# A decoder trunk on one core: layers written out, the prelude's modulation partly on TensorE, the next layer's modulation summed behind the attention, a bfloat16 turn in the experts, and the twofold batches apart

## The chip, the core and the metric

The kernel runs on 1 core of one Trainium2 chip. The metric is the device time of that core in microseconds for one launch, as the median of several runs. Times inside the kernel come from one profiled execution; the engines are called by the names of the profile: PE (TensorE), DVE (VectorE), ACT (ScalarE), POOL (GpSimd), SP (SyncE, which here only issues DMAs).

## The reference, cut to what matters

Two layers over 256 tokens of width 1024, all in float32. `c` is one conditioning vector, so the modulation (`shift`, `scale`, `gate`) is a product of one vector with a 1024 x 3072 matrix, twice per layer.

```python
for l in range(2):
    shift, scale, gate = split(silu(c) @ ada_mix_w[l] + ada_mix_b[l], 3)
    h = rmsnorm(x, norm_mix_g[l]) * (1 + scale) + shift
    x = x + gate * token_mixer(h)      # dilated attention | causal pooling | latent attention,
                                       # sigmoid gates, projection w_out
    shift, scale, gate = split(silu(c) @ ada_ffn_w[l] + ada_ffn_b[l], 3)
    h = rmsnorm(x, norm_ffn_g[l]) * (1 + scale) + shift
    x = x + gate * (shared_expert(h) + routed_experts(h))   # top 8 of 64 experts per token
return rmsnorm(x, final_g)
```

Each routed expert is `(silu(h @ w1) * (h @ w3)) @ w2` with 256 hidden columns, 3.15 MB of weights; all 64 experts of a layer are read.

## The kernel before

The program is written by hand, one instruction stream per engine, with semaphores; nothing is planned by a scheduler. It has a **prelude**, a loop `Fori(0, 2)` over the layers (L359) whose body is a **mixer block** and an **experts block**, and a final norm. Between blocks stands a barrier of all engines that also clears the semaphores.

Prelude (L191 to L293): SP loads `c`, `positions`, the 12.6 MB of `ada_mix_w[0]` in 16 pieces through a ring of eight slots, and `x` behind them. DVE adds every piece, weighted by `silu(c)`, into `ada_acc` (`ada_step`, L168; the shift and scale columns are read with a stride of eight), does the rotary angles after the second piece (L248) and small counts at the end. ACT does silu and sine, POOL the attention masks.

Mixer block (L395): PE sums `ada_acc` over the partitions with one-column matmuls (`sum_columns`, L810) and broadcasts the gate with two 512-column matmuls (`sum_gate`, L818); ACT and DVE do the norm (`norm_act` L315, `norm_dve` L324), DVE normalises (L347), PE transposes (`turn_pe`, L339), ACT applies scale and shift. Then PE runs the projections (`project`, L829) from a ring of two weight slots that SP fills, and the attention of 20 units, with the gates' projections between them. Meanwhile DVE sums `ada_ffn_w` of this layer before the attention and `ada_mix_w` of the next layer (in the last layer: of layer 0 again) during it; ACT issues these loads. PE sums `ada_ffn` ahead of the attention. The next layer's mix is summed at the start of the next mixer block, its gate after projection 1 (L879). Behind the attention come the softmax coefficients (DVE L757 to L783, with an Exp on ACT, L624), the transposes of y (L981), three branch products (L969; the pooling branch goes ahead, as it does not need y) and w_out (L1007). SP starts each mixer with ten small loads (L500), and ACT issues the first weight load.

Experts block (L1012): norm, router, top 8 and tables of work items are made on DVE and PE; each item is up to 64 (wide) or 32 (narrow) token slots of one expert. A batch has four items. Batch 0 has four fixed wide items; then come 6 narrow batches (wide and narrow items alternating), two adjoining *twofold* batches (four wide items on two experts each, for the four experts with most tokens), 8 narrow batches, and more if the counts ask for it (here none: 68 items per layer). SP refills a ring of four weight sets in this order (`refill_up`, `refill_down`, L1126 to L1135), each when the set's last product is done. Per item PE does `down`, a gather of the tokens of a later batch, `up` of the item after next, `turn` of the next item (L1636: two matmuls of 128x128 with 130 columns in float32r, which spread the slots' one-hot rows and weights over partitions, and two transposes), and `scatter` into four accumulators. At the end DVE multiplies by the gate and adds to `x` in eight steps (L1580, L1582).

The norms use ACT's Sqrt, whose table is loaded where the function is first needed.

Of the kernel before, what the change touches and what calls it, by code (L numbers as in the profile page):

```python
# [32 lines left out]
P = 128  # L33
D = 1024
# [32 lines left out]
FIRST_BATCHES, LAST_BATCHES = 6, 8  # L67
TWOFOLD = FIXED + BATCH_ITEMS * FIRST_BATCHES
TWOFOLD_SET = TWOFOLD
# [6 lines left out]
NO_ITEM = 1024.0  # L76
W_SLOTS = 2
ADA_SLOTS = 2
ADA0_SLOTS = 8
# [51 lines left out]
def hybrid_trunk(nc, t, out):  # L131
    stack = ExitStack()
    with stack:
# [20 lines left out]
        ada_acc = sb("ada_acc", [P, 3 * D])  # L154
# [4 lines left out]
        act_setup = sem("act_setup")  # L159
        dve_setup = sem("dve_setup")  # L160
        ada0_used = sem("ada0_used")
        ada0_loaded = [sem(f"ada0_loaded{i}") for i in range(ADA0_SLOTS)]

        def ada_source(w, n):

            return w.rearrange("(p k) n -> p k n", k=KD)[:, n // 2, 1536 * (n % 2):1536 * (n % 2 + 1)]

        def ada_step(dve, ring, n, loaded, used):  # L168

            k, half = (n // 2) % KD, n % 2  # L170
            slots = len(loaded)
            dve.wait_ge(loaded[n % slots], 16 * (n // slots + 1))
            columns = [ada_acc[:, D * part:D * (part + 1)].rearrange("p (k m) -> p k m", k=KD) for part in range(2)]
            w = ring[:, n % slots]
            if half == 0:
                pieces = ((columns[0], w[:, 0:D].rearrange("p (m k) -> p k m", k=KD)),
                          (columns[1][:, :, 0:P // 2], w[:, D:1536].rearrange("p (m k) -> p k m", k=KD)))
            else:
                pieces = ((columns[1][:, :, P // 2:P], w[:, 0:512].rearrange("p (m k) -> p k m", k=KD)),
                          (ada_acc[:, 2 * D:3 * D], w[:, 512:1536]))  # L180
            if k > 0:
                dve.wait_ge(used, 2 * (n - 1))
            for acc, part in pieces:
                if k == 0:
                    ins = dve.tensor_scalar(acc, part, silu_c[:, 0:1], None, ALU.mult)
                else:
                    ins = dve.scalar_tensor_tensor(acc, part, silu_c[:, k:k + 1], acc, ALU.mult, ALU.add)  # L187
                ins.then_inc(used, 1)


        with ExitStack() as scope, nc.Block() as block:  # L191
            diff = sb("diff", [P, TB, T], I32, scope)
            low = sb("low", [P, len(DILATIONS), TB, T], I32, scope)
            ok = sb("ok", [P, TB, T], F32, scope)
            tok = sb("tok", [P, 16], I32, scope)
            tokf = sb("tokf", [P, 16], F32, scope)
            pos_i = sb("pos_i", [P, TB], I32, scope)
            pos_f = sb("pos_f", [P, TB], F32, scope)
            ang = sb("ang", [P, TB, 2, ROPE // 2], F32, scope)
            turns = sb("turns", [P, TB, 2, ROPE // 2], F32, scope)  # L200
            c_col = sb("c_col", [P, KD], F32, scope)
            ada0_ring = sb("ada0_ring", [P, ADA0_SLOTS, 1536], F32, scope)

            @block.sync
            def _(sp):
                sp.dma_start(c_col[:], t["c"][0].rearrange("(p k) -> p k", k=KD)).then_inc(setup_dma, 16)
                sp.dma_start(pos_i[:], t["positions"][0].rearrange("(b p) -> p b", p=P),
                             allow_slow_non_contiguous=True).then_inc(setup_dma, 16)

                for n in range(2 * KD):  # L210
                    if n >= ADA0_SLOTS:
                        sp.wait_ge(ada0_used, 2 * (n - ADA0_SLOTS + 1))
                    sp.dma_start(ada0_ring[:, n % ADA0_SLOTS], ada_source(t["ada_mix_w"][0], n)
                                 ).then_inc(ada0_loaded[n % ADA0_SLOTS], 16)
                sp.dma_start(x[:], t["x"][0].rearrange("(b p) d -> p b d", p=P)).then_inc(setup_dma, 16)
                sp.wait_ge(setup_dma, 48)

            @block.gpsimd
            def _(pool):
                pool.memset(ident[:], 0.0).then_inc(pool_setup, 1)  # L220
                pool.memset(ones[:], 1.0).then_inc(pool_setup, 1)
                pool.iota(diff[:], [[P, TB], [-1, T]], base=0, channel_multiplier=1).then_inc(pool_setup, 1)
                pool.iota(tok[:], [[1, 16]], base=1, channel_multiplier=0).then_inc(pool_setup, 1)
                pool.wait_ge(pool_setup, 4)
                pool.affine_select(out=ident[:], in_=ident[:], compare_op=ALU.not_equal, fill=1.0, base=0,
                                   pattern=[[-1, P]], channel_multiplier=1).then_inc(pool_setup, 1)

                own = Count(pool, pool_setup)
                own.n = 5
                own.wait()  # L230
                pool.wait_ge(dve_setup, 1)
# [163 lines left out]
def mixer_block(nc, t, layer, g, sb, block):  # L395
# [91 lines left out]
    def _(sp):  # L487
# [13 lines left out]
        for n, (src, col, width) in enumerate(W_LOADS):  # L501
            if n == 0:
                continue
# [1361 lines left out]
```

## Time and profile before

| | us |
|---|---|
| median of 3 runs | 1862.67 (1858.57 to 1863.43) |
| profiled execution, its own time | 1864.14 |
| its span, first to last instruction | 1862.3 |
| PE busy | 1719.9 (92%) |
| DVE busy | 771.2 (41%) |
| ACT busy | 586.8 (32%) |
| POOL busy | 90.5 (5%) |
| mean granted clock of PE | 0.97 |
| DMA | 556.05 MB, mean 299 GB/s |

The profile gives each instruction's start, its duration, the idle time of its engine just before it and what ended that. A busy PE is not PE at its peak, since matmuls overlap and their ends are modelled; the start of the next instruction tells more than the end of one. A matmul in float32 has two records, one in float32r has one. Layer 0 runs from about 57 to 950 us, layer 1 from about 954 to 1850.

### The profile page before, as it was taken

How to read it: one execution, taken by the hardware profiler on the slowest of the kernel's cores; microseconds unless marked ns; L12 is line 12 of the kernel's file. 1: busy time of each engine (PE TensorE's matmuls, PEld its weight loads, DVE VectorE, ACT ScalarE, POOL GpSimd, SP SyncE). 2: the span in 40 equal slices, each digit the busy share in tenths (PEclk: the TensorE clock that was granted, in tenths of full speed). 3: DMA queues.
4: the chain of work that ended last, by engine and by line, in shares of the span. 5: the costliest groups of instructions: out<-in, count | busy, mean ns of one | idle time of the engine just before them, and what ended most of it. 6: DMA issues, size and time to landing. Idle time of an engine off the chain costs nothing. (4 is left out here: it accounts for less than half of the span.)

```text
span 1862.3 us, 31914 instructions
## 1 busy us (share of the span) xinstructions
PE 1719.9 (92%) x11272; PEld 1004.2 (54%) x11272; DVE 771.2 (41%) x1865; ACT 586.8 (32%) x1363; POOL 90.5 (5%) x187
## 2 busy tenths in 40 slices
PE   0799999879999999999969999997899999999995
PEld 0686555445555555555558755543645555555553
DVE  8463574343333333333326347642523333233333
ACT  0211322022444444444421132201244444344442
POOL 3000000000000000000000000000000000000000
PEclk9999999989999999999969989998899999999997
DMA  7666564246999978999947647521789999699994
GB/s 293 218 246 234 210 229 164 102 169 261 397 421 422 421 295 324 422 422 422 422 137 267 242 173 247 198 102 66 309 348 421 422 422 378 242 420 422 422 422 191
DMA packets 115165, 556.05 MB, mean 299 GB/s; under 512 B 13312, under 2 KB 18432, under 8 KB 65152
## 3 DMA queue, kind: packets, MB, share of 16 engines
q1 hardware_dynamic: 103776, 503.21, 67.5%
q10 hardware_dynamic: 11296, 51.65, 7.9%
q8 instruction: 52, 0.85, 0.2%
q14 instruction: 41, 0.34, 0.1%
HBM read 553.78 MB, written 1.05 MB: 298 GB/s over the span
## 5 line engine op out<-in xcount | busy, mean ns | idle before, releaser
L1601 PE MATMUL bank<-w,xg 128*64 128x512 f32 x1280 | 292.2, 598 | 0.0
L1617 PE MATMUL bank<-w,gT 128*64 128x512 f32 (+1 forms) x1536 | 216.7, 482 | 2.3 <-ACT gT L1286 1.3
L187 DVE SCALAR_TENSOR_TENSOR ada_acc<-ada_ring,silu_c,ada_acc 128x1024 f32<-128x1024 f32 (+1 forms) x140 | 188.9, 1404 | 46.6 <-DMA ada_ring<-in_ada_ffn_w 44.7
L1381 DVE TENSOR_REDUCE w_slot<-spread 128x1 f32<-128x4 f32 x136 | 21.4, 157 | 429.9 <-ACT spread L1284 429.9
L847 PE MATMUL bank<-wring,m_hT 128*128 128x512 f32 x448 | 199.4, 599 | 0.0
L1261 ACT ACTIVATE stage<-bank,mod_b,mod_a 128x256 f32 (+1 forms) x284 | 144.6, 561 | 91.9 <-PE bank L1665 90.7
L1601 PEld LDWEIGHTS bank<-w,xg 128*64 128x64 f32 x1280 | 85.0, 136 | 148.6 <-issue 137.6
L1284 ACT ACTIVATE spread<-bank 128x260 fp32r<-128x260 f32 x136 | 52.7, 387 | 336.6 <-PE bank L1648 336.6
L1665 PE MATMUL bank<-onehot,xn_hi 128*128 128x256 f32 x568 | 155.5, 307 | 1.7 <-DVE onehot L1392 1.7
L1665 PEld LDWEIGHTS bank<-onehot,xn_hi 128*128 128x128 f32 x568 | 107.0, 188 | 86.9 <-issue 84.7
L841 PE MATMUL bank<-m_hT,wring 128*128 128x256 f32 x672 | 147.4, 381 | 0.0
L1665 PE MATMUL bank<-onehot,xn_lo 128*128 128x256 f32 x568 | 140.7, 281 | 0.0
L841 PEld LDWEIGHTS bank<-m_hT,wring 128*128 128x128 f32 x672 | 128.8, 192 | 18.9 <-issue 1.3
L847 PEld LDWEIGHTS bank<-wring,m_hT 128*128 128x128 f32 x448 | 84.0, 191 | 99.7 <-issue 99.2
L1387 DVE SCALAR_TENSOR_TENSOR y_l<-bank,w_slot,y_h 128x512 fp32r<-128x512 f32 (+1 forms) x136 | 87.1, 641 | 91.1 <-ACT y_h L1293 86.6
L1223 POOL COPY xg<-stage 128x256 f32 (+3 forms) x136 | 71.7, 528 | 971.2 <-PE bank L1601 582.4
L1631 PE MATMUL bank<-y_h,spread 64*128 64x256 f32 (+1 forms) x1088 | 115.4, 316 | 2.2 <-DVE y_l L1387 2.2
L1359 DVE TENSOR_TENSOR up_sum<-bank,odd_half 64x512 f32<-64x512 f32 (+1 forms) x136 | 78.0, 573 | 82.4 <-ACT odd_half L1271 82.4
L1606 PE MATMUL bank<-w,xg 128*32 128x256 f32 x1792 | 108.6, 382 | 0.0
L1665 PEld LDWEIGHTS bank<-onehot,xn_lo 128*128 128x128 f32 x568 | 107.5, 189 | 0.1
L1617 PEld LDWEIGHTS bank<-w,gT 128*64 128x64 f32 (+1 forms) x1536 | 62.8, 121 | 79.2 <-issue 52.3
L1293 ACT ACTIVATE y_h<-bank,w_slot 128x512 fp32r<-128x512 f32 (+1 forms) x136 | 81.8, 601 | 65.0 <-PE bank L1617 63.7
(306 smaller groups left out, 1989.8 us busy)
## 6 DMA issues: line engine op xcount, KB each, us to landing
w<-in_exp_w SPq DMA_DIRECT2D x384, 1024.0 KB, 13.3
wring<-in_w_in SPq DMA_DIRECT2D x24, 2048.0 KB, 9.9
ada_ring<-in_ada_ffn_w ACTq DMA_DIRECT2D x32, 768.0 KB, 5.5
ada_ring<-in_ada_mix_w ACTq DMA_DIRECT2D x32, 768.0 KB, 4.3
ada_ring<-in_ada_mix_w SPq DMA_DIRECT2D x16, 768.0 KB, 7.0
wring<-in_w_out SPq DMA_DIRECT2D x4, 2048.0 KB, 8.1
w<-in_sh_w SPq DMA_DIRECT2D x6, 1024.0 KB, 8.7
wring<-in_w_ob SPq DMA_DIRECT2D x4, 1024.0 KB, 5.6
```

What stands on the lines that cost most here:

```text
L187: ins = dve.scalar_tensor_tensor(acc, part, silu_c[:, k:k + 1], acc, ALU.mult, ALU.add)
L841: mm = pe.matmul(ps[:, j * T:(j + 1) * T], w[:, k, col + P * j:col + P * (j + 1)], hT[:, k], start=(k == 0), stop=(k == KD - 1))
L847: mm = pe.matmul(ps[:, 0:width], hT[:, k, blk * P:(blk + 1) * P], w[:, k, col:col + width], start=(k == 0), stop=(k == KD - 1))
L1261: ins = act.activation(to[:, k], at[:, j * 256:(j + 1) * 256].rearrange("p (a s) -> p a s", a=1), ACT.Identity, bias=g["mod_b"][:, 1, k:k ...
L1293: act.activation(y_h[:, 0:cols], y_bank[:, 0:cols], ACT.Copy, scale=w_slot[:, i.parity:i.parity + 1]).then_inc(S["y_hi"], 1)
L1359: dve.tensor_tensor(up_sum[:, 0:cols], up_bank[i.parity][0:WIDE, 0:cols], odd_half[:, 0:cols], ALU.add).then_inc(S["added"], 1)
L1387: dve.scalar_tensor_tensor(y_l[:, 0:cols], y_bank[:, 0:cols], w_slot[:, i.parity:i.parity + 1], y_h[:, 0:cols].bitcast(F32), ALU.mult, ALU ...
L1601: mm = pe.matmul(up_bank[i.parity][odd * WIDE:(odd + 1) * WIDE, :], xg[:, i.parity, k], w13[:, i.slot, :, k], start=first, stop=last)
L1606: mm = pe.matmul(up_bank[i.parity][rows, 0:FF], xg[:, i.parity, k, 0:NARROW], w13[:, i.slot, m, k], start=first, stop=last)
L1617: mm = pe.matmul(y_bank[part * w:(part + 1) * w, 0:cols], gT[:, i.parity, j * w:(j + 1) * w], w2[:, i.slot, j, cols * part:cols * (part + ...
L1631: mm = pe.matmul(acc[q][:, blk * 256:(blk + 1) * 256], spread[rows, i.parity, blk, 0:P], y[rows, 256 * n:256 * (n + 1)], start=False, stop ...
L1665: mm = pe.matmul(to[:, 256 * j:256 * (j + 1)], xs[:, blk, k], onehot[:, blk], start=(blk == 0 and xs is xn_hi), stop=(blk == TB - 1 and xs ...
```

## The change

- **Layers written out.** The loop over the layers becomes Python's; `layer` is a constant in each block.
- **Prelude.** All of `ada_mix_w[0]` has room, in 8 chunks of 128 x 3072; `x` is loaded after the second. DVE adds only shift and scale, 2048 columns a chunk in natural order, and reorders in the last chunk; the gate is summed on PE by 16 matmuls with silu(c) repeated over 128 columns as weights. The norm of layer 0, the column sums and `mod_a`, `mod_b` are done in the prelude. ACT issues 18 small column loads for both layers ahead of silu.
- **Next layer's modulation.** In layer 0, PE sums columns and gate of `ada_mix[1]` right behind the last gate projection, and DVE takes them ahead of the softmax coefficients; the pooling branch of the second product waits for the gate's taking, as it needs the bank. In the last layer the loads and sums of the unused modulation go.
- **First loads of the mixer.** No small loads; SP issues weight load 0; `pool_w` lies in `scaled`.
- **Sqrt.** A small Sqrt at the end of each mixer and experts block on ACT.
- **Turn.** `rep_hot`, `ident_w` and the items' weights become bfloat16; a weight is split in three pieces (131 columns).
- **Twofold batches apart.** Runs of 5, 5 and 4 narrow batches with one twofold batch between them; the refills follow.
- **Tail of the experts.** DVE makes four products, POOL adds three quarters of them to `x`, DVE one.

The diff, cut to its core:

```diff
-FIRST_BATCHES, LAST_BATCHES = 6, 8
-TWOFOLD = FIXED + BATCH_ITEMS * FIRST_BATCHES
-TWOFOLD_SET = TWOFOLD
+RUNS = (5, 5, 4)
+TWOFOLD = (FIXED + BATCH_ITEMS * RUNS[0], FIXED + BATCH_ITEMS * (RUNS[0] + RUNS[1] + 1))
+TWOFOLD_SET = (TWOFOLD[0], TWOFOLD[1] - 2)
...
+                w = t["ada_mix_w"][0].rearrange("(p k) n -> p k n", k=KD)
+                for k in range(KD):
+                    if k == 2:
+                        sp.dma_start(x[:], t["x"][0].rearrange("(b p) d -> p b d", p=P)).then_inc(x_in, 16)
+                    sp.dma_start(ada0_w[:, k], w[:, k]).then_inc(ada0_loaded[k], 16)
...
+            @block.tensor
+            def _(pe):
+                pe.wait_ge(silu_made, 1)
+                for k in range(KD):
+                    pe.wait_ge(ada0_loaded[k], 16)
+                    for half in range(2):
+                        at = 2 * D + 512 * half
+                        mm = pe.matmul(bank[half][:], silu_rep[:, k], ada0_w[:, k, at:at + 512], start=(k == 0),
+                                       stop=(k == KD - 1))
+                mm.then_inc(gate0_summed, 1)
+                pe.wait_ge(ada0_added, KD + 1)
+                for part in range(2):
+                    for k in range(KD):
+                        mm = pe.matmul(bank[2][:, part * KD + k:part * KD + k + 1], ada0_cols[:, part, k], ones[:, 0:1],
+                                       start=True, stop=True)
+                mm.then_inc(ada0_summed, 1)
...
                 act.wait_ge(setup_dma, 32)
                 act.activation(silu_c[:], c_col[:], ACT.Silu).then_inc(act_setup, 1)
                 act.wait_ge(dve_setup, 2)
                 act.activation(cos_sin[:], ang[:], ACT.Sin).then_inc(act_setup, 1)
+                act.wait_ge(x_in, 16)
+                norm_act(act, Count(act, S["act_own"]), squares[:])
...
-                for n in range(2 * KD):
-                    ada_step(dve, ada0_ring, n, ada0_loaded, ada0_used)
-                    if n == 1:
-                        angles(dve, own)
+                dve.tensor_copy(silu_rep[:], silu_c[:, :, None].to_broadcast([P, KD, P])).then_inc(silu_made, 1)
+                angles(dve, own)
...
+                for k in range(KD):
+                    dve.wait_ge(ada0_loaded[k], 16)
+                    w = ada0_w[:, k, 0:2 * D]
...
+                        dve.scalar_tensor_tensor(ada0_acc[:], w, silu_c[:, k:k + 1], ada0_acc[:], ALU.mult, ALU.add
+                                                 ).then_inc(ada0_added, 1)
...
-        with nc.Fori(0, DEPTH) as layer:
+        for layer in range(DEPTH):
...
+        act.activation(small[:, 10:11], ones[:, 0:1], ACT.Sqrt).then_inc(S["act_own"], 1)
...
-            if u < 2 * KD:
+            if more and u < 2 * KD:
                 ada_steps(2 * KD + u, 2 * KD + u + 1)
+        if more:
+            take_columns(bank[6], layer + 1, 0, 2)
+            take_gate(1)
         dve.wait_ge(S["o_taken"], len(UNITS))
...
         for n in range(len(first)):
             project(n)
-            if n == 1:
-                sum_gate(0)
...
         project(len(projections) - 1)
-        branch(1, 1)
-        pe.wait_ge(S["proj_taken"], len(projections))
-        branch(0, 1)
+        if more:
+            pe.wait_ge(S["ada_used"], 8 * KD)
+            pe.wait_ge(S["pt_taken"], len(UNITS))
+            sum_columns(bank[6])
+            sum_gate()
+            pe.wait_ge(S["proj_taken"], len(projections))
+            branch(0, 1)
+            pe.wait_ge(S["ada_bcast"], 2)
+            branch(1, 1)
...
-    rep_hot = sb("rep_hot", [P, 2, TB, P], F32R)
-    ident_w = sb("ident_w", [P, 2, TB, P + 2], F32R)
+    rep_hot = sb("rep_hot", [P, 2, TB, P], BF16)
+    ident_w = sb("ident_w", [P, 2, TB, P + 3], BF16)
...
+        def refill(n):
+            refill_up(n + 5, (n + 1) % RING, last_item(n + 1))
+            refill_down(n + 4, n % RING, last_item(n))
...
+        for q in range(3):
+            cut = slice(256 * q, 256 * (q + 1))
+            pool.wait_ge(S["gated"], q + 1)
+            pool.tensor_tensor(x[:, :, cut], x[:, :, cut], scaled[q], ALU.add).then_inc(S["pool_own"], 1)
...
-            own.step(dve.tensor_tensor(part, acc[q][:].rearrange("p (b n) -> p b n", b=TB),
-                                       gate_ffn[:, None, cut].to_broadcast([P, TB, 256]), ALU.mult))
-            own.step(dve.tensor_tensor(x[:, :, cut], x[:, :, cut], part, ALU.add))
+            dve.tensor_tensor(scaled[q], acc[q][:].rearrange("p (b n) -> p b n", b=TB),
+                              gate_ffn[:, None, cut].to_broadcast([P, TB, 256]), ALU.mult
+                              ).then_inc(S["gated"], 1)
```

## Rows read from the trace of the kernel before

**Rows 1.** The page, part 1: busy us, share of span, instructions per engine.
```profile
PE 1719.9 (92%) x11272; PEld 1004.2 (54%) x11272; DVE 771.2 (41%) x1865; ACT 586.8 (32%) x1363; POOL 90.5 (5%) x187
```

**Rows 2.** Timeline, prelude: start, duration (us), engine, line, operation, tiles; idle before.
```profile
6.43 4.21 DVE L185 TENSOR_SCALAR ada_acc<-ada_ring,silu_c 128x1024 f32<-128x1024 f32 x4 [3.27 <-DMA ada_ring<-in_ada_mix_w]
...
17.66 36.72 DVE L187 SCALAR_TENSOR_TENSOR ada_acc<-ada_ring,silu_c,ada_acc 128x1024 f32<-128x1024 f32 x28
...
54.94 0.55 DVE L291 RECIPROCAL rcount<-rcount 128x64 f32<-128x64 f32 x1
...
62.27 2.23 DVE L347 TENSOR_SCALAR xn_o<-x,small 128x1024 f32<-128x1024 f32 x2
...
75.09 3.55 PE L821 MATMUL bank<-ada_acc,ones 128*128 128x512 f32 x4
```

**Rows 3.** Timeline, ends of blocks and norms of layer 0, start of layer 1.
```profile
395.23 0.69 DVE L806 TENSOR_TENSOR x<-x,scaled 128x512 f32<-128x512 f32 x1
...
397.34 1.06 ACT L318 ACTIVATE stage<-x 128x1024 f32<-128x1024 f32 x1 [32.43 <-PEq L362]
...
399.78 1.28 ACT L322 ACT_TABLE_LOAD   x1
...
399.95 0.17 DVE L328 RECIPROCAL small<-small 128x2 f32<-128x2 f32 x1
...
943.39 0.69 DVE L1580 TENSOR_TENSOR shared_g<-bank,gate_ffn 128x512 f32<-128x512 f32 x1 [1.43 <-PEq L1773]
...
948.47 0.69 DVE L1582 TENSOR_TENSOR x<-x,shared_g 128x512 f32<-128x512 f32 x1
...
956.05 1.06 ACT L318 ACTIVATE att<-x 128x1024 f32<-128x1024 f32 x1 [14.60 <-issue]
...
974.78 1.96 PE L821 MATMUL bank<-ada_acc,ones 128*128 128x512 f32 x4
```

**Rows 4.** Timeline, end of layer 0's attention, PE and DVE.
```profile
318.83 7.03 PE L969 MATMUL bank<-wring,uT 128*128 128x512 f32 x16
...
319.77 0.17 DVE L767 TENSOR_TENSOR fac<-fac,den 128x12 f32<-128x12 f32 x1 [5.79 <-ACT fac L624]
...
327.18 1.53 PE L981 MATMUL bank<-ident,q_y 128*128 128x128 f32 x12 [1.31 <-DVE q_y L783]
```

**Rows 5.** Windows: length; busy PE, PEld, DVE, ACT, POOL; clock, DMA, GB/s.
```profile
690.00:710.00 20.00, 20.00 (x122) 9.30 (x118) 5.66 (x15) 6.95 (x15) 1.46 (x3) 1.00 0.40 159
...
910.00:930.00 20.00, 19.95 (x184) 10.84 (x186) 6.28 (x17) 7.89 (x19) 1.02 (x2) 1.00 1.01 422
...
930.00:945.00 15.00, 10.51 (x116) 5.58 (x104) 5.22 (x13) 3.72 (x10) 0.00 (x0) 0.78 0.14 56
```

**Rows 6.** Timeline of PE, a wide and a narrow item of layer 0.
```profile
502.66 1.93 PE L1606 MATMUL bank<-w,xg 128*32 128x256 f32 x32
...
504.52 0.44 PE L1645 MATMUL bank<-ident_w,rep_hot 128*128 128x130 f32 x2
...
504.89 0.45 PE L1648 MATMUL bank<-ident,g_sb 64*128 64x64 f32 x2
...
516.59 1.93 PE L1606 MATMUL bank<-w,xg 128*32 128x256 f32 x32
```

**Rows 7.** By tile silu_c: count, ns min/median/max, first/last start, forms.
```profile
L187 DVE SCALAR_TENSOR_TENSOR ada_acc<-ada_ring,silu_c,ada_acc x140: 1121/1208/2089, 17.7 to 1187.3; 128x1024 f32<-128x1024 f32 x70, 128x512 f32<-128x512 f32 x70
```

**Rows 8.** Windows, the stretch of the ten small loads, columns as in Rows 5.
```profile
60.00:64.00 4.00, 3.61 (x17) 3.52 (x17) 2.63 (x8) 1.43 (x2) 0.00 (x0) 1.00 0.76 111
```

**Rows 9.** Timeline of PE, small matmuls with 128x128 weights in float32.
```profile
56.65 6.96 PE L814 MATMUL bank<-ones,ada_acc 128*128 128x1 f32 x32 [56.65 <-PEq L293]
...
71.50 3.78 PE L853 MATMUL bank<-wring,m_hT 128*128 128x32 f32 x32
...
194.35 3.71 PE L814 MATMUL bank<-ones,ada_acc 128*128 128x1 f32 x32
```

**Rows 10.** Timeline of POOL, a two-step scalar operation in the prelude.
```profile
4.07 1.93 POOL L234 TENSOR_SCALAR ok<-ok 128x512 f32<-128x512 f32 x1
```

More of the change, by code:

```diff
@@ L159, in hybrid_trunk @@
         act_setup = sem("act_setup")
+        cols_in = sem("cols_in")
         dve_setup = sem("dve_setup")
[L161 to L188, printed above, removed]
@@ L595, in _ @@
             ins.then_inc(S["mixed_taken"], 1)
-        for n in range(2 * KD, 2 * KD + ADA_SLOTS):
+        for n in range(2 * KD, 2 * KD + ADA_SLOTS if more else 0):
             load_ada(n)
@@ L610, in _ @@
                 ins.then_inc(S["p_ready"], 1)
-            if 1 <= u and u + 1 < 2 * KD:
+            if more and 1 <= u and u + 1 < 2 * KD:
                 load_ada(2 * KD + u + 1)
@@ L1187, in _ @@
+        refill_down(n + 4, done % RING, n + shift)
     @block.gpsimd
@@ L1338, in _ @@
         batch(whole.first, whole.narrow(0))
-        with act.Fori(0, FIRST_BATCHES - 1) as b:
-            batch(whole.narrow(0, b), whole.narrow(1, b))
-        batch(whole.narrow(FIRST_BATCHES - 1), whole.twofold(0))
-        batch(whole.twofold(0), whole.twofold(1))
-        batch(whole.twofold(1), whole.narrow(FIRST_BATCHES))
+        m = 0
+        for n, run in enumerate(RUNS[:-1]):
+            with act.Fori(0, run - 1) as b:
+                batch(whole.narrow(m, b), whole.narrow(m + 1, b))
+            m += run
+            batch(whole.narrow(m - 1), whole.twofold(n))
+            batch(whole.twofold(n), whole.narrow(m))
         act.wait_ge(S["extra_in"], 1)
         batches = more_batches(act)
-        with act.Fori(0, batches + (LAST_BATCHES - 1)) as b:
-            batch(whole.narrow(FIRST_BATCHES, b), whole.narrow(FIRST_BATCHES + 1, b))
-        batch(whole.narrow(FIRST_BATCHES, act.snap(batches + (LAST_BATCHES - 1))), None, gathers=False)
+        with act.Fori(0, batches + (RUNS[-1] - 1)) as b:
+            batch(whole.narrow(m, b), whole.narrow(m + 1, b))
+        batch(whole.narrow(m, act.snap(batches + (RUNS[-1] - 1))), None, gathers=False)
+        act.activation(small[:, 10:11], ones[:, 0:1], ACT.Sqrt).then_inc(S["act_own"], 1)
     @block.vector
@@ L1564, in _ @@
         batch(whole.first, whole.narrow(0))
[L1565 to L1569 removed]
+        m = 0
+        for n, run in enumerate(RUNS[:-1]):
+            with dve.Fori(0, run - 1) as b:
+                batch(whole.narrow(m, b), whole.narrow(m + 1, b))
+            m += run
+            batch(whole.narrow(m - 1), whole.twofold(n))
+            batch(whole.twofold(n), whole.narrow(m))
         dve.wait_ge(own.sem, own.n)
         batches = more_batches(dve)
[L1572 to L1574 removed]
+        with dve.Fori(0, batches + (RUNS[-1] - 1)) as b:
+            batch(whole.narrow(m, b), whole.narrow(m + 1, b))
+        batch(whole.narrow(m, dve.snap(batches + (RUNS[-1] - 1))), None, gathers=False)
         dve.wait_ge(S["acc_ready"], 1)
```

529 lines of the change are left out of this document (295 added, 234 removed).

## The prediction

> **What bounds the kernel now.** I read the page first [rows 1]: TensorE (PE) is busy 92% of the span, no other engine half of it, so a term counts only where PE stands still or where PE itself loses work. The chain that ended last reaches back only through the final norm, so I went to the timeline of PE alone and marked every place where it is idle. There are few: the prelude and the first norm, 64 us [rows 2], each later norm and the gap between the layers [rows 3], and 1.3 us at the end of each attention [rows 4]. Projections, attention and experts run on PE without a gap. Second, by windows, the weight stream: in the experts it stands at 422 GB/s, as fast as it ever goes, except for a dip about the two adjoining twofold batches [rows 5]. So the experts are near two limits at once: a wide and a narrow item take PE 13.93 us (502.66 to 516.59) [rows 6], and their two sets, 6.29 MB, take the stream 14.9 us at 422 GB/s. The stream falls behind by 1 us a pair and lives on the ring's lead; the view of PE's waits in the experts names no weight, only DVE and ACT, 4 us in all.
>
> **The change, part by part.** The sum is made against the profiled execution, 1864.14 us with a span of 1862.3; the median of the three runs is 1.47 lower, and I take that off at the end.
>
> 1. Prelude. Now VectorE (DVE) sums the modulation in 28 steps that run without a pause to 54.4 [rows 2]; DVE, not the loads, is last. After, DVE adds 2048 columns per chunk, without the gate, in natural order. The row of this instruction spans 1.12 us (512 strided, or 1024 dense) to 2.09 (1024 strided) [rows 7], so a dense 2048 takes about 2.2, seven of them 15.4. The loads then end last. The first 0.79 MB was in use at 6.43 [rows 2]; the other 11.8 MB of weights and x (1.05 MB, now ahead of six chunks) need 12.84 MB / 422 GB/s = 30.4 us, so 36.9. The 18 small column loads, now on ACT's queue, take a share of the same engines: in the window where ten of them ran, the DMA share was 0.76 at 111 GB/s, a quarter of the full rate [rows 8], so half of 4 us went to them and other slow pieces; for two layers 0 to 4 us, I take 2. The last chunk is there at 38.9. Behind it: two DVE adds of 1024 (1.12 to 2.09 each; 3.2), 32 PE records of one column (3.71 in the attention, 6.96 at the start [rows 9]; 5.3), three small DVE steps (0.5) and the barrier (54.94 + 0.55 to 56.65, 1.2 [rows 2, 9]): normalising starts at 49.1 instead of 62.27, **-13.2** (44.5 to 53.8, so -17.8 to -8.5). The gate's 16 matmuls on PE lie under the loads (0.89 a record, 32 records, 28 us), the norm's squares and Sqrt table too; if PE falls behind, the last chunk's two, 3.6 us, come on top. The 18 issues stand ahead of silu on ACT, and silu ahead of everything on DVE: the angles (10.64 to 17.66, 7.0 [rows 2]), the counts and 15.4 of adds must fit before 38.9, which leaves silu until about 13; at 0.6 each the issues end at 11.6. Then the gate sum of layer 0 leaves PE, 3.55 [rows 2]; the same four records took 1.96 in layer 1 [rows 3], so what slowed it may only move on to the projection behind: -1.8 to -3.5, I take **-2.6**.
>
> 2. Next layer's modulation behind the attention of layer 0. Behind the last gate projection PE gets 32 column records (3.71 [rows 9]) and four gate records (3.55 [rows 2]). Who waits: DVE. Its in-order stream now holds the two takings ahead of the softmax coefficients; the gate's adds (two of 512 columns at 0.69 [rows 3], 1.3 in a row) need PE's last record. Before, the coefficient chain ran from 319.77, when ACT had taken the last projection (it ends at 318.8), to PE's next start at 327.18 [rows 4]; the ten small first steps (0.17 each [rows 3], 1.6) had been done during the projection. After: 318.8 + 3.6 + 3.5 + 0.1 + 1.3 = 327.3, the first steps 1.6 more, then the same 7.4: PE goes on at 336.4 instead of 327.18: **+9.2**. PE's two branch parts (7.03) end at 333.1 and are hidden. With the gate records at 1.96, +7.6; with another hop, +10.2. Only layer 0 pays.
>
> 3. bfloat16 turn. Two fp32r matmuls of 130 columns take 0.37 us of PE per item now (504.52 to 504.89) [rows 6]; the two transposes behind them are left. No bf16 matmul is in the trace. One end: the 32-column records with the same 128x128 weights, 3.78 / 32 = 0.118 each [rows 9], so 0.24 for two and 0.13 saved. Other end: half of that, as the operand has half the bytes: 0.25 saved. I take 0.21, nearer to the second because the column work also drops. 68 items x 2 layers = 136: **-28.6** (-17.7 to -34). Everything behind the turn (ACT's copies, the scatter) hangs on the transposes' end and shifts with it. The Trainium skill (TensorE: Matmul & The Clock Gate, "Back-to-back issue gap") gives about 81 ns per pair of weight load and matmul at 128 columns, sustained; no run here shows it yet. By that, two cost 0.16, 0.21 is saved and the term is -28.
>
> 4. Twofold batches apart. Nothing by itself: PE waits for no weight now. It is the cover for part 3. PE's pair falls to 13.5, the stream stays at 14.9, the lag grows by 2.8 us per batch. In runs of 6 and 8 that is 17 and 22 us, more than the lead of some 13 us (three items' time, 21, less one set's load, 7.5); in runs of 5, 5 and 4 it stays near it, the wide items at the edges give back some, and each twofold batch (33 us of PE for two sets, 14.9 of stream) makes it up. So I cost it at nothing; with the cover gone, part 3 loses up to half.
>
> 5. Layers written out. From DVE's last add (948.47 + 0.69) to ACT's first square (956.05) lie 6.9 us; at the mixer's end, without a loop's edge, 1.4 (395.92 to 397.34) [rows 3]: **-5.5** (-3.5 to -6; the low end if the new code has to be fetched). Layer 1's gate sum leaves PE's path, **-2.0**; the column sums there at its start lay under the norm. The ten small loads ahead of SP's weights go too, hidden before.
>
> 6. Sqrt's table. The load (399.78, 1.28 us) is ahead of Sqrt in the norm, and the reciprocal that Sqrt needs is done at 400.12 [rows 3]; loaded one stage earlier, under PE's last matmuls, that saves 0.85 at four norms: **-3.4** (0 if each stage reloads; -5.1 at most).
>
> 7. Tail of the experts. Eight DVE steps from 943.39 to 949.16 [rows 3] become four, with three adds on GpSimd (POOL), each behind its product. An add on POOL is not in the trace: from DVE's 0.69 to the 1.93 of POOL's two-step scalar operation on the same shape [rows 10]; I take 1.35: 944.1 + 3 x 1.35 = 948.2, -1.0 per layer, **-2.0** (-4.4 to +3). The Trainium skill says that this speaks against the move: GPSIMD Engine Reference, "Elementwise - side-by-side cycle accounting", has POOL's add 1.96 times as slow as DVE's; 0.69 x 1.96 is 1.35, three in a row still end 1 us earlier, by that page too.
>
> 8. Free: 12.6 MB and 32 adds fewer in layer 1's attention (PE sets its pace), the third weight piece and the reordered tables (under PE's gathers; 1.3 us per layer without), three more iotas.
>
> Sum: -13.2 - 2.6 + 9.2 - 28.6 - 5.5 - 2.0 - 3.4 - 2.0 = -48.1: 1816 in that execution, **1815** for the median.
>
> **Rivals.** (a) The turn gives nothing: PE meets the weights. For it: 422 GB/s in the window up to 930 [rows 5], 12 us before PE's last item ends. Against: the lag worked out in 4. Price 28.6: 1843. (b) The sums of part 2 are hidden, if DVE takes them late; the order in the code speaks against it. 1806. (c) Slower than before: the refills after each twofold batch wait, in SP's order, for the second use of a set; the dip that cost nothing (690 to 710 at 159 GB/s [rows 5]) then comes twice, the stream's end moves from 932 (the last window moves 0.8 MB, 2 us [rows 5]) by up to 22 us per layer, and PE waits for it. With part 3 void and 44 us more, 1888. It decides for slower if the last weight lands more than 20 us later in the layer than now (then the saving outside the experts, 19.5 us, is eaten twice over); the lead speaks against it.
>
> **How the numbers follow.** Forecast 0.80, (a) 0.11, (b) 0.05, (c) 0.04. The bounds of all terms together reach from -66 to -21, 1797 to 1842; all at one end is unlikely, and (a) lies at the upper end: 1799 to 1841. Same means within 0.3% (5.6 us), about what a measurement of this kernel can tell from no change. Faster 0.95: forecast, (a), (b) and a little less; same 0.02; slower 0.03, from (c).
>
> **What would show it.** Normalising starts near 49, not before 44 or after 54. In layer 0 PE idles about 3 us ahead of the y transposes and DVE's gate adds stand ahead of the coefficients; in layer 1 not. The pair of items falls from 13.93 to about 13.5, with no PE wait for weights. The stream dips twice, shorter. From DVE's or POOL's last add to the first square of layer 1 about 1.5 us. No table load between square and Sqrt. Wrong if the pair stays at 13.9 (a), if y's transposes follow the branches without a gap (b), or if PE waits for weights behind a twofold batch (c).

## The result, and the profile after

The changed kernel takes **1850.69 us** (median of four runs, 1848.40 to 1851.83) against 1862.10 for the kernel before in the same comparison (1858.57 to 1863.43): a ratio of 0.994 with a 95% interval of 0.9923 to 0.9957. It is faster, by 0.6% or 11 us and not by 48; the forecast of 1815 and its range, 1799 to 1841, lie below the measured time. The profiled execution took 1850.04 us with a span of 1847.9, 14.4 less than the span of before.

I read it as before: the page first, then the timelines stage by stage, each start subtracted from the one of before. The page's first part answers to [rows 1]: TensorE (PE) lost 9 us of work, VectorE (DVE) 60, and little else stands in it.

```profile
PE 1710.7 (93%) x11300; PEld 985.1 (53%) x11300; DVE 710.7 (38%) x1817; ACT 588.9 (32%) x1367; POOL 98.0 (5%) x199
```

The stages, start to start, in the two profiled executions (us):

| Stretch | before | after | difference |
|---|---|---|---|
| start to layer 0's normalising | 62.27 | 77.45 | +15.18 |
| to U's projection | 16.20 | 12.79 | -3.41 |
| to the transposes of y | 248.71 | 255.75 | +7.04 |
| to the first square of the experts | 70.16 | 72.45 | +2.29 |
| to normalising | 4.76 | 3.84 | -0.92 |
| to the first down projection of the items | 58.29 | 59.63 | +1.34 |
| to the tail of the experts | 483.00 | 473.10 | -9.90 |
| to layer 1's first square | 12.66 | 6.21 | -6.45 |
| layer 1: to normalising | 4.76 | 3.84 | -0.92 |
| to U's projection | 15.77 | 12.78 | -2.99 |
| to the transposes of y | 251.25 | 248.31 | -2.94 |
| to the experts' square, then normalising | 75.18 | 74.03 | -1.15 |
| to the first down projection | 58.39 | 58.94 | +0.55 |
| to the tail | 482.89 | 473.12 | -9.77 |
| to the final square | 7.62 | 6.18 | -1.44 |
| to the end | 10.39 | 9.48 | -0.91 |

The differences add up to the 14.4 of the spans. The first row is the surprise: 13 less was forecast, 15 more came. The timeline of the prelude, which answers to [rows 2] (start, duration, engine, line, operation; idle before it):

```profile
5.19 0.58 ACTq L323 DMA_DIRECT2D cols<-in_ckv_norm_g  x1
5.80 10.61 ACTq L323 DMA_DIRECT2D cols<-in_norm_mix_g  x1
...
36.05 2.85 ACTq L323 DMA_DIRECT2D cols<-in_ckv_norm_g  x1
40.23 0.21 ACT L326 ACTIVATE silu_c<-c_col 128x8 f32<-128x8 f32 x1
40.47 0.69 DVE L367 COPY silu_rep<-silu_c 128x1024 f32<-128x1024 f32 x1 [37.31 <-ACT silu_c L326]
...
49.78 14.64 DVE L382 SCALAR_TENSOR_TENSOR ada_acc<-ada_w,silu_c,ada_acc 128x2048 f32<-128x2048 f32 x6
...
64.53 3.75 DVE L387 SCALAR_TENSOR_TENSOR ada_cols<-ada_w,silu_c,ada_acc 128x1024 f32<-128x1024 f32 x2
68.33 6.99 PE L283 MATMUL bank<-ones,ada_cols 128*128 128x1 f32 x32 [11.01 <-DVE ada_cols L387]
...
77.45 2.19 DVE L224 TENSOR_SCALAR xn_o<-x,small 128x1024 f32<-128x1024 f32 x2 [1.58 <-PEq L403]
```

And the windows over the same stretch, columns as in [rows 5]:

```profile
30.00:35.00 5.00, 0.00 (x0) 0.00 (x0) 0.00 (x0) 0.00 (x0) 0.00 (x0) 1.00 1.02 420
35.00:40.00 5.00, 0.00 (x0) 0.00 (x0) 0.00 (x0) 1.06 (x1) 0.00 (x0) 1.00 0.83 239
```

The weights flow at 420 GB/s and are in by about 39 us; the forecast had 38.9. But nothing uses them: ScalarE (ACT) issues its column loads up to 38.90 and computes silu only then, at 40.23 (a table load of 1.28 us lies between), and DVE, which needs silu, is idle until 40.47. All of the sums come behind the loads instead of beside them. ACT's queue took nine loads at 0.4 to 0.7 us each, to 5.77; the tenth held the engine for 10.61 us.

In the kernel before, SP had issued ten such loads from 56.75 to 61.9 us, one every 0.5 to 0.6 us, and they landed sooner. The first row shows two of those issues; the other two give the median time from issue to landing (the last number, us) of the same kind of load, before and after:

```profile
59.56 0.86 SPq L500 DMA_DIRECT2D cols<-in_ada_mix_b  x2
```

```profile
cols<-in_ada_mix_b SPq DMA_DIRECT2D x4, 4.0 KB, 3.1
```

```profile
cols<-in_ada_mix_b ACTq DMA_DIRECT2D x4, 4.0 KB, 13.5
```

The end of layer 0's attention answers to [rows 4]:

```profile
330.20 3.63 PE L879 MATMUL bank<-ones,ada_acc 128*128 128x1 f32 x32
333.69 1.96 PE L886 MATMUL bank<-ada_acc,ones 128*128 128x512 f32 x4
335.69 1.29 DVE L715 TENSOR_TENSOR gate_mix<-bank,gate_mix 128x512 f32<-128x512 f32 x2 [1.39 <-PE bank L886]
...
338.58 0.17 DVE L832 TENSOR_TENSOR fac<-fac,den 128x12 f32<-128x12 f32 x1
...
345.99 2.82 PE L1054 MATMUL bank<-ident,q_y 128*128 128x128 f32 x12 [3.47 <-DVE q_y L848]
```

PE has the sums of the next layer, 5.6 us, between the last gate projection and the branches, DVE has the gate's adds (335.69) ahead of the coefficients (338.58), and PE idles 3.47 us ahead of y's transposes, where it idled 1.31. The transposes then take 2.82 us, 1.53 before: in 346 to 350 the granted clock is 0.59.

A wide and a narrow item answer to [rows 6]:

```profile
523.40 1.93 PE L1701 MATMUL bank<-w,xg 128*32 128x256 f32 x32
525.26 0.29 PE L1740 MATMUL bank<-ident_w,rep_hot 128*128 128x131 bf16 x2
525.48 0.45 PE L1743 MATMUL bank<-ident,g_sb 64*128 64x64 f32 x2
...
537.04 1.93 PE L1701 MATMUL bank<-w,xg 128*32 128x256 f32 x32
```

The pair takes 13.64 us (13.93 before), the turn's two matmuls 0.22 (525.26 to 525.48) where they took 0.37. PE's waits in the experts name no weight.

The edge between the layers and the norm behind it answer to [rows 3]:

```profile
955.01 0.69 DVE L1673 TENSOR_TENSOR shared_g<-bank,gate_ffn 128x512 f32<-128x512 f32 x1 [1.43 <-PEq L1870]
955.79 1.27 POOL L1336 TENSOR_TENSOR x<-x,shared_g 128x512 f32<-128x512 f32 x1 [22.60 <-DVE shared_g L1673]
...
957.53 1.29 DVE L1677 TENSOR_TENSOR x<-x,xg 128x512 f32<-128x512 f32 x1
958.23 1.71 POOL L1336 TENSOR_TENSOR x<-x,xg 128x512 f32<-128x512 f32 x1
961.22 1.06 ACT L195 ACTIVATE att<-x 128x1024 f32<-128x1024 f32 x1 [6.64 <-PEq L413]
...
964.03 0.20 ACT L199 ACTIVATE small<-small 128x2 f32<-128x2 f32 x1 [0.48 <-DVE small L205]
...
965.06 2.19 DVE L224 TENSOR_SCALAR xn_o<-x,small 128x1024 f32<-128x1024 f32 x2
```

From the last add (959.94) to the first square are 1.3 us, 6.9 before; no table load stands between square and Sqrt.

### The profile page after: what moved, and what is told of

It reads as the page before. It is cut to its first block and busy times, and to the rows that moved or that the text cites. A ratio compares the mean times of both kernels' runs of the same rounds, so it can differ in the third digit from the quotient of the medians.

```text
span 1847.9 us, 31402 instructions
## 1 busy us (share of the span) xinstructions
PE 1710.7 (93%) x11300; PEld 985.1 (53%) x11300; DVE 710.7 (38%) x1817; ACT 588.9 (32%) x1367; POOL 98.0 (5%) x199
## 5 line engine op out<-in xcount | busy, mean ns | idle before, releaser
L1469 DVE TENSOR_REDUCE w_slot<-spread 128x1 f32<-128x6 f32 x136 | 21.7, 160 | 410.3 <-ACT spread L1368 410.3
L1368 ACT ACTIVATE spread<-bank 128x262 fp32r<-128x262 f32 x136 | 53.1, 391 | 317.5 <-PE bank L1743 317.5
L525 DVE SCALAR_TENSOR_TENSOR ada_acc<-ada_ring,silu_c,ada_acc 128x1024 f32<-128x1024 f32 (+1 forms) x84 | 114.1, 1409 | 47.7 <-DMA ada_ring<-in_ada_ffn_w 44.1
L1301 POOL COPY xg<-stage 128x256 f32 (+2 forms) x136 | 71.7, 528 | 952.1 <-PE bank L1696 570.1
```

## The experiments

Each run is the changed kernel with the edit that is shown, measured beside the kernel before. In these comparisons the median of the kernel before lay between 1862.1 and 1865.1, so a few us between the medians of two runs from different comparisons say little, and the rows of the traces decide. The theory after reading the trace: the prelude's loads on ACT's queue hold silu, and this alone took 27 us of the forecast gain; the turn gives 0.15 per item and not 0.21. The rivals stand in the expectations.

**silu ahead of the column loads.**

```diff
 @block.scalar
 def _(act):
+    act.wait_ge(setup_dma, 32)
+    act.activation(silu_c[:], c_col[:], ACT.Silu).then_inc(act_setup, 1)
     for layer in range(DEPTH):
         ...
                 act.dma_start(cols[:, layer, ...], src, ...)
-    act.wait_ge(setup_dma, 32)
-    act.activation(silu_c[:], c_col[:], ACT.Silu).then_inc(act_setup, 1)
```

> The changed kernel with one edit: ScalarE computes silu(c) before it issues the 18 small column loads. Theory A (the loads hold up silu, and silu holds up every sum): in the changed kernel silu ran at 40.23 us though c had long landed, the weights had all landed by about 41 us, and the eight multiply-adds then ran one behind the other to 68.3. With silu at about 3.4 us the adds follow the weights; after the last weights come 3.75 us of the last two adds, 3.6 to 7.0 of the records, 0.5 and 1.6, so normalising starts at 50 to 54 us in place of 77.45, and the time is 1823 to 1828 us. Theory B (the column loads themselves land last and the prelude waits for them, or the adds are the bound): normalising stays at 70 or later and the time at 1844 to 1851.

Measured: **1824.3 us** (1822.9 to 1826.8), ratio to before 0.979 (0.977 to 0.982), a span of 1820.8. Its timeline of the prelude:

```profile
3.34 0.21 ACT L313 ACTIVATE silu_c<-c_col 128x8 f32<-128x8 f32 x1 [1.27 <-DMA pos_i<-in_positions]
...
10.52 17.29 ACTq L325 DMA_DIRECT2D cols<-in_norm_mix_g  x1
...
37.72 3.84 DVE L387 SCALAR_TENSOR_TENSOR ada_cols<-ada_w,silu_c,ada_acc 128x1024 f32<-128x1024 f32 x2 [1.44 <-DMA ada_w<-in_ada_mix_w]
...
41.62 6.40 PE L283 MATMUL bank<-ones,ada_cols 128*128 128x1 f32 x32 [1.89 <-DVE ada_cols L387]
...
50.15 2.19 DVE L224 TENSOR_SCALAR xn_o<-x,small 128x1024 f32<-128x1024 f32 x2 [1.58 <-PEq L403]
```

Normalising starts at 50.15 in place of 77.45: 27.3 us, and the span is 27.1 shorter. Theory A holds. The loads stand in the queue as long as before (the eighth holds ACT for 2.98 us, the tenth now for 17.29, the last to 39.2), and no sum waits for them: the last DVE adds follow the last weights at 37.72.

**Nine loads ahead of silu, nine behind the sine.**

```diff
-    for layer in range(DEPTH):
+    def load_columns(layer):
         ...
+    load_columns(0)
     act.wait_ge(setup_dma, 32)
     act.activation(silu_c[:], c_col[:], ACT.Silu).then_inc(act_setup, 1)
     ...
     act.activation(cos_sin[:], ang[:], ACT.Sin).then_inc(act_setup, 1)
+    load_columns(1)
     act.wait_ge(x_in, 16)
```

> The changed kernel with ScalarE's nine column loads of layer 0 left ahead of silu and the nine of layer 1 put behind the sine. Theory A1 (ScalarE's DMA queue takes the first nine at 0.4 to 0.6 us each, and only the later ones wait while the weights flow, as the tenth's 10.61 us shows): silu at 6 to 8 us, normalising within 2 us of the run with silu first, time 1823 to 1830 us. Theory A2 (each load ahead of silu costs its share, 38.9 us for 18 or 2.2 each): silu at about 20 us, the angles to 27, the adds back to back to 47.5, normalising at about 58, time 1830 to 1834.

Measured: **1823.8 us** (1821.6 to 1827.2), ratio 0.979 (0.976 to 0.982). Its timeline:

```profile
5.52 0.55 ACTq L323 DMA_DIRECT2D cols<-in_ckv_norm_g  x1
7.39 0.21 ACT L328 ACTIVATE silu_c<-c_col 128x8 f32<-128x8 f32 x1
...
16.74 6.58 ACTq L323 DMA_DIRECT2D cols<-in_ada_mix_b  x2
...
50.21 2.19 DVE L224 TENSOR_SCALAR xn_o<-x,small 128x1024 f32<-128x1024 f32 x2 [1.61 <-PEq L406]
```

Nine loads cost 5.3 us of issuing and no time at the end: silu at 7.39, normalising at 50.21, as with silu first. So it is not each load that has a price of 2 us: here, as in the changed kernel, the first nine were taken in some 5 us, and those behind them were held while the weights flowed. In all three runs the last issue ends at about the same time (38.9, 39.2 and 38.9 us), shortly behind the last weights, wherever the loads began. Theory A1 holds, A2 falls. Three things differ from the ten quick loads of the kernel before: their number, the weight stream beside them and the engine that issues them; no run takes one of them away alone.

**DVE's takes behind the coefficients.**

```diff
-        if more:
-            take_columns(bank[6], layer + 1, 0, 2)
-            take_gate(1)
         dve.wait_ge(S["o_taken"], len(UNITS))
         ...
             dve.tensor_tensor(ya, ya, heads_o[:, qb, 8:12], ALU.add).then_inc(S["y_ready"], 1)
+        if more:
+            take_columns(bank[6], layer + 1, 0, 2)
+            take_gate(1, (0, 7))
```

(PE's gate sums go to banks 0 and 7, and PE waits for the take behind y's transposes.)

> The changed kernel with only VectorE's order changed: it takes the next layer's modulation after y's coefficients (the gate's sums lie in two other banks for that), and TensorE's sums stay where they are. Theory A (the step as it was forecast: VectorE's takes ahead of the coefficients make the 9.2 us): about 9 us less, 1842 us. Theory B (TensorE's 5.6 us of sums lie on the path by themselves, VectorE's order costs only the added wait ahead of y's transposes, 3.47 against 1.31 us, and their lower clock, 2.82 against 1.53): 3.5 to 5 us less, 1846 to 1847.

Measured: **1846.1 us** (1842.0 to 1848.6), ratio 0.990 (0.987 to 0.993), a span of 1845.2. PE's rows, and the windows of the same stretch:

```profile
333.04 4.01 PE L879 MATMUL bank<-ones,ada_acc 128*128 128x1 f32 x32
336.91 3.76 PE L886 MATMUL bank<-ada_acc,ones 128*128 128x512 f32 x4
340.46 8.27 PE L1031 MATMUL bank<-wring,uT 128*128 128x512 f32 x16
348.57 1.47 PE L1055 MATMUL bank<-ident,q_y 128*128 128x128 f32 x12
```

```profile
333.00:337.00 4.00, 4.00 (x34) 3.96 (x32) 2.82 (x11) 0.80 (x3) 0.00 (x0) 0.89 0.63 205
337.00:341.00 4.00, 4.00 (x6) 1.74 (x6) 3.73 (x14) 0.00 (x0) 0.00 (x0) 0.50 1.05 393
341.00:345.00 4.00, 4.00 (x8) 1.62 (x7) 1.84 (x6) 0.00 (x0) 0.00 (x0) 0.76 0.16 59
```

PE's wait for y is gone, and the sums stay on its path: nearer to B (3.5 to 5 less) than to A's 9. The times of this run and of the changed kernel overlap in their ranges, so it is the rows that decide. From DVE's taking of layer 0's own gate (its adds out of PE's banks, ahead of the attention) to the experts' first square are 203.4 us in place of 205.5: 2.2 less, even below B. The rows also show what took part of it back: PE was busy without a pause, yet behind the 32 one-column records the granted clock is 0.50 (1.2 GHz of the two levels), the gate's records take 3.76 us in place of 1.96 and the branches 8.27 in place of 7.03.

**PE's sums in a gap of PE.**

```diff
         project(len(projections) - 1)
-        if more:
-            ... sum_columns(bank[6]); sum_gate() ...
         branch(1, 1)
         ...
+        if more:
+            pe.wait_ge(S["branch_taken"], 3)
+            sum_columns(bank[2])
+            sum_gate(0)
         pe.wait_ge(S["mix_ready"], 1)
```

(DVE takes them behind the mix, from banks 2, 0 and 1.)

> The changed kernel with TensorE's sums of the next layer's modulation moved from ahead of y's transposes to behind the last branch, where TensorE waits 3.67 us for the mix, and VectorE's takes behind the mix. Theory A (what the part costs layer 0 is TensorE's own 5.6 us of sums plus 2.2 us of added waiting and a lower clock after it, 9.3 us from U's projection to the end of the mixer): all of it goes but the 1.9 us that the sums exceed the 3.67 us gap by, so 7 to 8 us less, 1843 us (1841 to 1846). Theory B (the cost is elsewhere in that stretch, in the loads or VectorE's adds behind the attention): no change, 1849 to 1852.

Measured: **1839.3 us** (1833.6 to 1843.5), ratio 0.986 (0.983 to 0.989); the profiled execution has a span of 1841.4, 6.5 less than the changed kernel's at nearly the same mean clock (0.968 and 0.967). PE's rows:

```profile
341.15 1.53 PE L1043 MATMUL bank<-ident,q_y 128*128 128x128 f32 x12 [1.31 <-DVE q_y L845]
...
371.04 4.74 PE L879 MATMUL bank<-ones,ada_acc 128*128 128x1 f32 x32
375.64 3.76 PE L886 MATMUL bank<-ada_acc,ones 128*128 128x512 f32 x4
```

From the taking of layer 0's own gate to the experts' first square are 198.0 us in place of 205.5: 7.5 less, theory A's 7 to 8. The rest of the median's 11.4 goes with the clock: two of the four executions had a mean granted clock of 0.975 and 0.976 and were 4.5 to 10 us shorter than the two at 0.968. The sums themselves take longer here, 4.74 and 3.76 us at a granted clock of 0.79 and 0.50 (371 to 375, 375 to 379).

**The turn in fp32r again.**

```diff
-    rep_hot = sb("rep_hot", [P, 2, TB, P], BF16)
-    ident_w = sb("ident_w", [P, 2, TB, P + 3], BF16)
+    rep_hot = sb("rep_hot", [P, 2, TB, P], F32R)
+    ident_w = sb("ident_w", [P, 2, TB, P + 2], F32R)
     ...
-    item_w = sb("item_w", [P, TB, ITEMS, 3], BF16)
+    item_w = sb("item_w", [P, TB, ITEMS, 2], F32R)
```

> The changed kernel with the turn back in fp32r (two weight parts and 130 columns, as before the change). Theory A (the bfloat16 turn saves what its rows show: its two matmuls start 0.22 us apart from what follows against 0.37, so 0.15 per item, and 136 items): 20 us more, 1868 to 1873 us. Theory B (the forecast's 0.21 per item, the rest of it lost again elsewhere): 28 us more, 1878 us. Theory C (TensorE was held by something else in the experts, the turn gives nothing): 1849 to 1852 us.

Measured: **1870.9 us** (1867.6 to 1874.4), 20.3 more than the changed kernel, ratio to before 1.0035 (1.0023 to 1.0048). From the first down projection to the tail the experts take 482.7 and 482.8 us in the two layers, in place of 473.1: 19.3 more in all. Theory A holds. Without the bfloat16 turn the change as a whole is 0.35% slower than the kernel before. PE's rows:

```profile
498.49 0.44 PE L1737 MATMUL bank<-ident_w,rep_hot 128*128 128x130 f32 x2
498.86 0.33 PE L1740 MATMUL bank<-ident,g_sb 64*128 64x64 f32 x1
```

**Each matmul of the turn cut in two; each issued twice.**

```diff
-                pe.matmul(spread_psum[:, blk], rep_hot[...], ident_w[:, i.parity, blk], ...)
+                for part in (slice(0, 66), slice(66, P + 3)):     # the cut turn
+                    pe.matmul(spread_psum[:, blk, part], rep_hot[...], ident_w[:, i.parity, blk, part], ...)
+                for _ in range(2):                                # the doubled turn
+                    pe.matmul(spread_psum[:, blk], rep_hot[...], ident_w[:, i.parity, blk], ...)
```

> The changed kernel with each bfloat16 matmul of the turn cut in two, 66 and 65 columns in place of 131, so four matmuls per item in place of two, each with its weight load; the columns are the same in all. Theory A (a matmul with its weight load has a price of its own of about 0.11 us here, however few its columns: the reason why the turn came to 0.22 us and not to the forecast's 0.16): 0.22 us more per item, 136 items, 30 us more, 1880 us. Theory B (the columns set the 0.11 us): no change, 1849 to 1853 us. Theory C (load of 0.097 us in the trace and columns one behind the other): in between, about 1864 us.

> The changed kernel with each of the turn's two bfloat16 matmuls issued twice, with the same result: four matmuls of 131 columns per item. The cut turn showed that four of 66 cost what two of 131 do, so the number of matmuls has no price. Theory A (the columns are the price, 131 in 0.11 us): 0.22 us more per item, 136 items, 30 us more, 1880 us. Theory B (half of the 0.22 us is a fixed price of going from the up projection's matmuls to the turn's, and the 262 columns take the other half): 0.11 more per item, 15 us more, 1866 us. Theory C (all of it is fixed): no change, 1851 us.

Measured: cut **1851.4 us** (1849.1 to 1856.4), ratio 0.994 (0.992 to 0.996), no change; doubled **1865.1 us** (1858.7 to 1868.0), ratio 1.001 (0.999 to 1.002), 14.5 more. The turn of a wide item, of the cut and then of the doubled kernel:

```profile
503.96 0.30 PE L1741 MATMUL bank<-ident_w,rep_hot 128*128 128x66 bf16 x4
504.19 0.33 PE L1744 MATMUL bank<-ident,g_sb 64*128 64x64 f32 x1
```

```profile
501.22 0.40 PE L1741 MATMUL bank<-ident_w,rep_hot 128*128 128x131 bf16 x4
501.55 0.33 PE L1744 MATMUL bank<-ident,g_sb 64*128 64x64 f32 x1
```

Four matmuls of 66 columns take 0.23 us (503.96 to 504.19), two of 131 take 0.22, four of 131 take 0.33 (501.22 to 501.55). So the columns have a price, 262 more for 0.11, or 0.055 for a matmul of 131; the matmul as such has none beyond 0.01; and the other 0.11 of the 0.22 is there once per turn, however it is cut. Theory B of the doubled turn holds; over both item loops it is 12.3 us more, 0.09 per item. What that fixed part is (the step from the up projection's float32 matmuls, or the one to the transposes) was not told apart.

**The operand's rows 132 elements apart.**

```diff
-    ident_w = sb("ident_w", [P, 2, TB, P + 3], BF16)
+    ident_w = sb("ident_w", [P, 2, TB, P + 4], BF16)
```

> The changed kernel with the rows of the turn's bfloat16 operand 132 elements apart in place of 131; the matmuls still read 131. Theory A (rows at an odd multiple of two bytes slow the reads, so that 131 columns take 0.11 us): the turn takes less than 0.22 us, up to 0.1 less per item, 1837 to 1847 us. Theory B (the row's place is of no matter): no change, 1849 to 1853 us.

Measured: **1854.5 us** (1847.9 to 1856.7), ratio 0.995 (0.993 to 0.997): nothing is gained, theory B. The median is 1.5 us above B's range, but the item loops take 473.1 us in both layers, as in the changed kernel.

**The twofold batches side by side again.**

```diff
-RUNS = (5, 5, 4)
+RUNS = (6, 0, 8)
         ...
-            batch(whole.twofold(n), whole.narrow(m))
+        batch(whole.twofold(0), whole.twofold(1))
+        batch(whole.twofold(1), whole.narrow(m))
```

> The changed kernel with the two twofold batches one behind the other again (six narrow batches, two twofold, eight narrow). Theory A (with the quicker turn TensorE overtakes the weights behind two twofold batches in a row, by the forecast's count of the stream against the items, at 0.15 us saved per item): TensorE waits 1 to 2 us for weights in each layer behind the second twofold batch, 1852 to 1855 us. Theory B (the order is of no matter, the lead covers it): no wait for weights, 1849 to 1852 us.

Measured: **1857.5 us** (1853.2 to 1864.3), 6.8 more than the changed kernel, ratio 0.997 (0.996 to 0.999). PE's waits for weights on the wide up projections, in both layers (engine, line, what it waited for: total us, times, longest), and the two waits of layer 0 in the timeline, the second on a narrow one:

```profile
PE bank L1696 <- DMA w<-in_exp_w: 4.1, 3, 2.3
```

```profile
937.72 3.65 PE L1696 MATMUL bank<-w,xg 128*64 128x512 f32 x16 [1.44 <-DMA w<-in_exp_w]
945.18 1.93 PE L1701 MATMUL bank<-w,xg 128*32 128x256 f32 x32 [1.08 <-DMA w<-in_exp_w]
```

PE now waits for weights, 2.5 us in layer 0 and 2.7 in layer 1, and the item loops are 3.2 and 3.4 us longer. Theory A holds, at somewhat more than its size, and the place is not right behind the twofold batches but at the layer's last items, when the lag has eaten the lead. Apart, the batches give nothing by themselves; with the quicker turn they keep the weights ahead.

**Both edits that gave time.** silu ahead of the loads, and the next layer's sums in PE's gap:

> The changed kernel with both edits that gave time: silu ahead of the column loads, and the next layer's sums on TensorE in the gap behind the last branch. Theory A (the two are in stages that don't touch, 26.4 and 11.4 us by their runs): 1813 us (1811 to 1818). Theory B (an earlier start makes a later stage wait, for the ring's weights of layer 0 or the experts' first weights): 1820 or more.

Measured: **1810.9 us** (1805.3 to 1817.8), ratio to before 0.973 (0.970 to 0.975). It beats both kernels. The median lies just below theory A's range, and the gains add: the profiled execution of the changed kernel, 1850.0 at a mean clock of 0.967, less 27.1 and 6.5 by the two spans is 1816.4, and the two executions of this run at 0.967 and 0.968 took 1817.8 and 1816.4; the others had a higher clock. Normalising starts at 48.32 and no later stage waits for it, so theory B falls.

## Why the prediction was wrong

Term by term, forecast against the table of stages above:

| Step | forecast | measured |
|---|---|---|
| 1, normalising starts | -13.2 | **+15.2** |
| 1, layer 0's gate off PE | -2.6 | -3.4 |
| 2, next layer's modulation | +9.2 | +9.3 |
| 3, bfloat16 turn | -28.6 | **-19.7** |
| 4, twofold batches apart | 0 | 0 |
| 5, edge between the layers | -5.5 | -5.6 |
| 5, layer 1's gate off PE | -2.0 | -3.0 |
| 6, Sqrt's table | -3.4 | -3.7 |
| 7, tails | -2.0 | -2.3 |
| 8, the rest | 0 | -1.3 |
| sum | -48.1 | -14.4 |

**Step 1 failed**, and it is 28.4 of the 33.7 us by which the sum was off. The sentence that failed is "at 0.6 each the issues end at 11.6": the issues ended at 38.90. The step had the right order, the issues ahead of silu on ACT, and the right condition, silu until about 13: in the changed kernel the last adds start 24.1 us after DVE got silu (40.47 to 64.53), so for weights that are in at 37.7 silu had to be there by 13.6. It sized the issues by the ten small loads of the kernel before, which SP issued 0.56 us apart ([rows 8] shows only the end of that stretch), and took eighteen on ACT's queue beside a full weight stream to go at that pace. With silu first, normalising starts at 50.15 (49.1 forecast), but two errors cancel in that: the weights are in 1.2 us earlier than forecast (37.7 against 38.9), and what stands behind them takes 12.4 us and not 10.2. The gate's matmuls, priced at 28 us under the loads, took 16.1 in the changed kernel (from 41.22). The rivals (a) to (c) all lay in the experts and the attention; the one that came, ACT held by its own queue, was not among them, though the step named its condition. With silu first the kernel takes 1824.3 us, 9 above the forecast; that is about the size of what step 3 lacks.

**Step 3 was mis-sized**, by 8.9 us. The mechanism held: the turn is shorter, everything behind it shifts with it, and the pair fell from 13.93 to 13.64 us. The saving is 0.15 per item, 0.145 over the whole loop, and not the 0.21 that was taken between bounds of 0.13 and 0.25; the row of 0.118 per small record was the nearer end. The Trainium skill (TensorE: Matmul & The Clock Gate, "Back-to-back issue gap") gives about 81 ns for a pair of load and matmul at 128 columns, sustained, by which, as an estimate, the turn would take 0.16; the trace shows 0.22, and the measurement decides. The same page of the Trainium skill ("Wait — 56ns, not 53.3ns?") has one matmul behind another at its columns over 2.4 GHz and about 2.5 ns, an estimate of 57 ns for 131 columns; the 0.055 us of a further matmul, here with its weight load, is near that and below 81 ns.

**Step 2 came to its sum in part by chance.** DVE's takes ahead of the coefficients are there, as forecast, and PE idles 3.47 us; with the gate's records at 1.96 us, for which the step had +7.6, y's transposes come 7.0 us later. The other 2.3 of the 9.3 lie behind the start of y's transposes, with a lower clock there (0.59 in 346 to 350), which the step did not have. Counted from the taking of layer 0's own gate to the experts' first square, the cost is 9.7 us (205.5 against 195.8), and 9.6 to 11.7 over the eight traces in which this stretch has the same code. The price that failed is rival (b)'s: it had all of the 9.2 hidden if DVE takes late, but with DVE's order undone PE's own 5.6 us of sums stay on the path.

**Steps 4 to 7 held.** Rival (c), waits for weights behind a twofold batch, did not come; waits of 5.2 us in all come, at the layers' last items, when the batches are put side by side. Rival (a) fell with the pair, rival (b) with the idle time ahead of y's transposes. POOL's adds took 1.27, 1.26 and 1.71 us against the 1.35 that were taken. The Trainium skill's 1.96 (GPSIMD Engine Reference, "Elementwise - side-by-side cycle accounting") is 1.84 in the trace, 1.27 to 0.69. In the rest (8), the stretches ahead of the items are 1.9 us longer and layer 1's attention 3.2 shorter; in the trace of before the granted clock was 0.77 in 1090 to 1100 and 0.50 in 1100 to 1105, about layer 1's one-column records, against 1.00 in the changed kernel. From those records to the end of the projection behind them it took 18.7 us and not 14.4, so these 3.2 us are the clock's and not earned by the change. So is 1.3 of the 3.0 for layer 1's gate: a projection there took 4.93 us before and 3.62 after.

## What to carry to other kernels

A DMA issue is an instruction of the engine that issues it: before loads are put ahead of work on an engine, ask how many the queue takes while the other streams run, and put the one small operation that everybody waits for ahead of them. Price an issue by rows in which the queue was as full as it will be; a condition that a forecast names ("silu until about 13") deserves a rival of its own with its price. A sum that can be done at any time belongs into a gap of the engine that is the bound, and whoever only moves the taker's place leaves the producer's work on the path.

## What the runs showed of the hardware that was not expected

- ACT's DMA queue took nine small column loads in 5 us; with eighteen beside SP's weight stream of some 420 GB/s the engine stood in the issues until about 39 us, when the weights had landed, the tenth alone 10.61 us in one run and 17.29 in another.
- The bfloat16 turn, between float32 matmuls and transposes, has a fixed part of about 0.11 us beside 0.055 for each matmul of 131 columns; cutting the matmuls in two changed it by 0.01, and the place of the operand's rows made no difference.
- 32 one-column matmuls in a row keep PE busy and are still followed at times by a spell at a granted clock of 0.50: in 337 to 341 in the run with DVE's late takes, not in 334 to 342 of the changed kernel with the same records, where the clock fell to 0.59 only behind an idle time of 3.47 us. In the traces of other runs with this code unchanged, the gate's records behind them take 3.76 us (the cut, the doubled and the nine-loads kernel) or 1.96 (silu first, the fp32r turn, the aligned rows), so a single trace does not show what an edit does to the clock.
- Executions of one kernel differ with the mean granted clock: spans of 1841.4 us at 0.968 and 1831.5 at 0.976, for the kernel with the sums in the gap.
- DVE's and POOL's adds took longer side by side: the last add on DVE 1.29 us beside POOL's, the same shape 0.69 alone, and POOL's last, begun beside it, 1.71 against 1.27.
